# Expert rows gathered into 128 partitions instead of 52, and brought into columns by a product with a selection matrix

## The chip, the cores and the metric

The kernel runs on one core of a Trainium2 chip. The metric is the device time of one execution in microseconds. The kernel before took 1611.14 us (median of three runs, 1608.13 to 1611.4).

## The reference, cut to what matters

One layer of a streaming encoder is computed for 256 prompt frames (with 16 learned ones ahead of them) and 8 x 16 sample frames, all in float32 with 2048 channels: a gated short convolution and a diagonal state-space mixer, merged, an output projection, and then a mixture of experts, to which the change belongs. 384 tokens reach it; each picks one of four groups and in it two of eight experts, so there are 768 choices over 32 experts, 24 each on average.

```
def hier_moe(v, w_coarse, w_fine, w_gate, w_up, w_down):
    t = v.reshape(-1, D)
    pc = softmax(t @ w_coarse);  pg, gi = top_k(pc, 1)              # one group of 4
    lf_g = (t @ w_fine), the 8 columns of group gi
    vals, ei = top_k(lf_g, 2);   wk = softmax(vals) * pg            # two experts of 8
    gates = sum over the two choices of one_hot(gi * 8 + ei, 32) * wk
    act = silu(t @ w_gate[e]) * (t @ w_up[e]) * gates[:, e]         # 2048 -> 256 per expert
    out = sum over e of act @ w_down[e]                             # 256 -> 2048
```

## The kernel before

The program is written by hand, engine by engine, with semaphores; the order of the instructions of each engine is the order in the code. About the first 960 us are the projections and the two mixers. The expert stage follows, from 965 to 1565 us, and a last normalisation.

Ahead of the expert stage, all tokens' normalised rows stand in a table in device memory (`vbuf`, written by ACT's queue in four parts, counted by `v_out`). PE forms the logits (L1128). DVE (L1727 to 1772) finds each token's experts and its place in each expert's list: `r(12, 14)` holds the place of each choice, `oc` (L1760) is the one-hot of that place over `C` = 52 places, and six products of PE (L1172) turn it into `slots`, which for each of 52 places (partitions) and 32 experts holds the token's row in `vbuf` and its row in the output table. Empty places hold a number far out of bounds. An expert with more than 52 tokens would set a flag and go through a second path at the end, which these inputs don't take.

Then 32 experts run one after the other. Each has 6 MB of weights: gate and up in four blocks of 1 MB, down in two. SP loads a block into one of six buffers (`mraw`) as soon as the block's predecessor is used up. For the four gate and up blocks ACT makes a rounded copy (`mHg`, L802), and DVE the rest (`mLg`, L1776), which frees the buffer. PE's order for one expert `e` is `body` (L1222): transpose the activations of expert e-1 (L1208), multiply expert e's rows by gate and up (L1198), transpose the gathered rows of expert e+1 (L1187), multiply expert e-1's activations by down (L1218). The gathered rows of e+1 are therefore needed in the middle of expert e.

POOL issues the gathers. `gather_e` (L1974) waits for the gather before, copies the indices of expert e out of `slots` (L1976), waits until PE has transposed the expert before, and issues an indirect transfer (L1963) of 52 rows of 8 KB, where rows out of bounds are left out. `scatter_e`, on the same queue behind it, writes the results of an earlier expert into the output table (L1969). Gathers 0 to 2 come ahead of the loop, and each `gather_e(e + 1)` in the loop stands before `scatter_e(e - 2)`.

The transposes of the gathered rows take 16 instructions for an expert, each of which moves 64 (or 68) rows of 128 channels into 64 columns of a bank:

```
n = XS_ if k else CM                       # 64, or 68 for the first of a bank
ins = pe.transpose(PS[:, 2 + b, k * XS_:k * XS_ + n], xg[0:n, c:c + P], ident[0:n, 0:n])
```

ACT copies 52 of each 64 columns out (`xh`, L808), DVE the remainders (`xl`, L1781).

Of the kernel before, what the change touches and what calls it, by code (L numbers as in the profile page):

```python
# [26 lines left out]
U32 = mybir.dt.uint32  # L27
I32 = mybir.dt.int32
ALU = mybir.AluOpType
# [3 lines left out]
P = 128  # L33
# [4 lines left out]
MRAW = 6  # L38
C = 52
CM = 68  # L40
EPS = 1e-6
# [4 lines left out]
FAR = 1 << 20  # L46


def build(nc, ins, outs):
# [33 lines left out]
    with ctx:  # L83
# [169 lines left out]
        iota_c = rt("iota_c", 10560, [P, C])  # L253
        oc = rt("oc", 10784, [P, 2, Q, C])
        etog = rt("etog", 12512, [P, 2, Q, NE, 2])
        etok = etog
# [68 lines left out]
        rdc = sem("rdc")  # L325
        cst = sem("cst")
        es_done, pos_done = sem("es_done"), sem("pos_done")
        oc_done, slp_done = sem("oc_done"), sem("slp_done")
# [587 lines left out]
        def _(pe):  # L916
# [238 lines left out]

            pe.wait_ge(cst, 4)
            pe.wait_ge(es_done, 1)
# [10 lines left out]
            ins.then_inc(pos_done, 1)  # L1168

            pe.wait_ge(oc_done, 1)  # L1170
            for m in range(2 * Q):
# [7 lines left out]
            def xt_(e):  # L1179

                pe.wait_ge(xg_in, e * 16 + 16)
                ge(pe, xl_done, 2 * e)
                for b in range(2):
                    for k in range(UK):
                        n = XS_ if k else CM
                        c = (UK * b + k) * P
                        ins = pe.transpose(PS[:, 2 + b, k * XS_:k * XS_ + n], xg[0:n, c:c + P], ident[0:n, 0:n])  # L1187
                    ins.then_inc(xg_tr, 1)
# [109 lines left out]
        def _(dve):  # L1298
# [427 lines left out]
            iot = lambda n: iota_e[t, 0:n].unsqueeze(1).to_broadcast([TQ, Q, n])  # L1726
            dve.wait_ge(cst, 4)  # L1727
            dve.wait_ge(htr, 4 * NOB)
# [28 lines left out]
            for kk in range(2):  # L1757
                R(TT(ep[t, kk], pos, ek[t, kk], ALU.mult))
            R(dve.tensor_reduce(flat(r(12, 14)), ep[t].rearrange("p k q e -> p (k q) e"), AX.X, ALU.add))
            TT(oc[t].rearrange("p k q c -> p (k q) c"), iota_c[t, :].unsqueeze(1).to_broadcast([TQ, 2 * Q, C]),  # L1760
               flat(r(12, 14)).unsqueeze(2).to_broadcast([TQ, 2 * Q, C]), ALU.is_equal).then_inc(oc_done, 1)
# [5 lines left out]
            dve.nop().then_inc(h_rs, 1)  # L1767

            dve.wait_ge(slp_done, 1)
            R(TS(efar[0:C, :], PS[0:C, 6, 0:2 * NE], 0.0, float(FAR + 1), ALU.is_equal, ALU.mult))  # L1770
# [120 lines left out]
        def _(pool):  # L1891
# [47 lines left out]
            for q, (src, _) in enumerate(XR):  # L1939
# [13 lines left out]
                      allow_small_or_imprecise_dtypes=True).then_inc(cst, 1)  # L1953
            pool.wait_ge(cst, 3)
            pool.affine_select(out=lst[:, :], in_=one[:, :], compare_op=ALU.is_gt, fill=0.0, base=0,
# [4 lines left out]

            def gather(s):
                pool.nop().then_inc(pl, 1)
                pool.indirect_dma_start(out=xg[0:C, :], out_offset=None, in_=vbuf[:, :],  # L1963
                                        in_offset=bass.IndirectOffsetOnAxis(ap=idg[0:C, 0:1], axis=0),
                                        bounds_check=TN - 1, oob_is_err=False).then_inc(s, 16)
# [8 lines left out]
            def gather_e(e):  # L1974
                ge(pool, xg_in, e * 16)
                pool.tensor_copy(idg[0:C, :], slots[0:C, e, 0:1]).then_inc(ix_done, 1)  # L1976
                pool.wait_ge(ix_done, e + 1)
                ge(pool, xg_tr, e * 2)
                gather(xg_in)

# [7 lines left out]
            pool.wait_ge(xgz, 1)  # L1988
            pool.wait_ge(sl_done, 1)
            pool.wait_ge(v_out, 16 * NOB)  # L1990
            gather_e(0)
            gather_e(1)
            gather_e(2)
            with pool.Fori(2, NE - 1) as e:
                gather_e(e + 1)
                scatter_e(e - 2)
# [6 lines left out]
            with pool.If(over > 0):  # L2003
                pool.wait_ge(tab_ok, 16)
                pool.wait_ge(rt_done, 1)
                for q in range(Q):
                    for kk in range(2):
                        pool.indirect_dma_start(
                            out=tab[:, :], out_offset=bass.IndirectOffsetOnAxis(ap=trow[0:TQ, q, kk:kk + 1], axis=0),
                            in_=tval[0:TQ, q, kk, :], in_offset=None, bounds_check=C * NITEM - 1,  # L2010
                            oob_is_err=False).then_inc(sc_out, 16)
                pool.wait_ge(osl_in, 16)
                with pool.Fori(0, (MORE - 1) * NE) as n:
                    pool.tensor_copy(idg[0:C, :], oslots[0:C, n + NE, 0:1]).then_inc(o_ix, 1)
                    pool.tensor_copy(ids[0:C, :], oslots[0:C, n + NE, 3:4]).then_inc(o_ix, 1)
                    pool.tensor_copy(scl[0:C, :].bitcast(U32), oslots[0:C, n + NE, 1:3]).then_inc(o_ix, 1)
                    pool.wait_ge(o_ix, n * 3 + 3)
                    gather(o_x)
                    pool.wait_ge(o_ye, n + 2)
                    scatter(o_y)  # L2020
                    pool.wait_ge(o_y, n * 16 + 16)
# [29 lines left out]
```

## Time and profile before

| | |
|---|---|
| three runs | 1611.4, 1611.14, 1608.13 us; median 1611.14 |
| the profiled execution | 1611.62 us, span 1609.5 us |
| PE busy | 1488.7 us, 92% of the span |
| DVE, ACT, POOL busy | 938.8, 681.5, 419.2 us |
| read from device memory | 336.89 MB, 222 GB/s over the span |
| transfer engines, by slices of 40 us | mostly two to four tenths busy until 960 us, nine tenths and more from 1006 to 1530 |
| largest piece of the chain in the expert stage | landing of the up weights, 21% of the span |

The profile is one execution. A busy share says how long an engine had work in hand, not whether that work set the end; the chain of waits says the latter. Matmuls overlap, so the duration of one is longer than the step from one to the next; where many stand in a row, the step is what counts.

### The profile page before, as it was taken

The numbers are of one execution on the slowest core, as the hardware profiler recorded it, in microseconds if no ns is written. First come the engines' busy times: TensorE is split into PE (matmuls) and PEld (weight loads), VectorE is DVE, ScalarE is ACT, GpSimd is POOL, SyncE is SP. The second block draws the span as 40 slices with busy tenths as digits, with TensorE's granted clock in tenths as the row PEclk, the third lists the DMA queues.
The fourth block names the chain that finished last, engine by engine and source line by source line (L and its number), as shares of the span: only waits on it lengthen the run. The fifth ranks groups of instructions, "written<-read, shape, count | busy, mean of one in ns | idle before, by whom it ended". The sixth has DMA issues, their size and how long they took to land.

```text
span 1609.5 us, 20267 instructions
## 1 busy us (share of the span) xinstructions
PE 1488.7 (92%) x7374; PEld 1173.8 (73%) x7374; DVE 938.8 (58%) x1231; ACT 681.5 (42%) x662; POOL 419.2 (26%) x560
## 2 busy tenths in 40 slices
PE   5989899999999999999999994999999998999893
PEld 4979799989999999999988883555455454445441
DVE  4649648989678344332354337766656566656634
ACT  5233232233232233222232235666666666666641
POOL 1278999944960000000000002111111111111100
PEclk9999899999999999999999997999999999999996
DMA  7424233343433346334443426999999999999955
GB/s 195 113 64 132 79 105 105 105 133 105 131 105 111 125 138 207 121 123 130 130 143 139 150 99 242 350 395 374 377 380 374 375 375 373 375 370 382 366 203 235
DMA packets 167231, 343.50 MB, mean 213 GB/s; under 512 B 25442, under 2 KB 112674, under 8 KB 155256
## 3 DMA queue, kind: packets, MB, share of 16 engines
q1 hardware_dynamic: 154672, 321.80, 57.1%
q0 software_dynamic: 5632, 15.96, 2.7%
q10 hardware_dynamic: 6872, 4.99, 1.0%
q8 instruction: 37, 0.61, 0.2%
q14 instruction: 18, 0.15, 0.0%
HBM read 336.89 MB, written 20.50 MB: 222 GB/s over the span
## 4 chain that ended last, share of the span: by engine, by line
PE 62%; DMA 23%; DVE 8%; ACT 5%; issue 2%; ACTq 0%; POOL 0%; DVEq 0%; SPq 0%; POOLq 0%
PE PS L987 43%; DMA mraw_b<-w_up 21%; PE PS L1110 8%; DVE mLg L1776 4%; ACT mHg L802 3%; PE PS L1218 3%; PE PS L1198 2%; PE PS L1004 1%; PE PS L948 1%; PE PS L1016 1%; DMA vbuf<-xt 1%; PE PS L969 1%; DVE spL L1306 1%; PE PS L1187 1%; ACT sq L630 0%
## 5 line engine op out<-in xcount | busy, mean ns | idle before, releaser
L987 PE MATMUL PS<-uHL,spH 128*128 128x384 f32 (+1 forms) x1984 | 520.7, 344 | 3.3 <-DVE CT L1558 2.3
L1306 DVE TENSOR_TENSOR spL<-raw,spH 128x2048 fp32r<-128x2048 f32 x100 | 235.5, 2355 | 288.2 <-ACT spH L600 286.8
L987 PEld LDWEIGHTS PS<-uHL,spH 128*128 128x128 f32 x1984 | 363.5, 189 | 17.7 <-issue 15.0
L600 ACT ACTIVATE spH<-raw 128x2048 fp32r<-128x2048 f32 x100 | 191.4, 1914 | 394.4 <-PE PS L987 298.9
L987 PE MATMUL PS<-uHL,spL 128*128 128x384 f32 (+1 forms) x992 | 338.6, 341 | 0.0
L1198 PE MATMUL PS<-mHg,xT 128*128 128x512 f32 x512 | 213.3, 417 | 34.9 <-DVE mLg L1776 34.9
L1218 PE MATMUL PS<-mraw_b,aT 128*68 128x512 f32 x512 | 226.6, 595 | 2.1 <-ACT aT L815 2.0
L1776 DVE TENSOR_TENSOR mLg<-mraw_b,mHg 128x2048 fp32r<-128x2048 f32 x64 | 146.3, 2292 | 126.3 <-ACT mHg L802 126.3
L1198 PE MATMUL PS<-mLg,xT 128*64 128x512 f32 x512 | 208.1, 406 | 0.0
L987 PEld LDWEIGHTS PS<-uHL,spL 128*128 128x128 f32 x992 | 188.7, 190 | 0.0
L1776 DVE TENSOR_TENSOR mLg<-mraw_a,mHg 128x2048 fp32r<-128x2048 f32 x64 | 143.9, 2288 | 68.3 <-ACT mHg L802 67.9
L1198 PEld LDWEIGHTS PS<-mHg,xT 128*128 128x128 f32 x512 | 101.1, 198 | 92.1 <-DVE mLg L1776 44.7
L1218 PEld LDWEIGHTS PS<-mraw_b,aT 128*68 128x68 f32 x512 | 69.1, 140 | 134.1 <-issue 129.3
L802 ACT ACTIVATE mHg<-mraw_b 128x2048 fp32r<-128x2048 f32 x64 | 121.9, 1910 | 101.9 <-DMA mraw_b<-w_gate 57.5
L802 ACT ACTIVATE mHg<-mraw_a 128x2048 fp32r<-128x2048 f32 x64 | 119.1, 1906 | 27.3 <-PE PS L1198 25.7
L987 PE MATMUL PS<-tHL,spH 128*128 128x384 f32 x512 | 130.2, 335 | 0.0
L1969 POOL DMA_INDIRECT ybuf<-yo,ids x32 | 30.4, 950 | 301.1 <-ACT yo L821 293.2
L1110 PE MATMUL PS<-spH,mHL 128*128 128x512 f32 x384 | 98.8, 393 | 1.1 <-DVE spL L1306 1.1
L987 PEld LDWEIGHTS PS<-tHL,spH 128*128 128x128 f32 x512 | 92.5, 188 | 0.6 <-issue 0.6
L1198 PEld LDWEIGHTS PS<-mLg,xT 128*64 128x64 f32 x512 | 71.7, 140 | 21.2
L987 PE MATMUL PS<-tHL,spL 128*128 128x384 f32 x256 | 85.7, 335 | 0.0
L1110 PEld LDWEIGHTS PS<-spH,mHL 128*128 128x128 f32 x384 | 71.2, 188 | 15.9 <-issue 1.5
(326 smaller groups left out, 1667.6 us busy)
## 6 DMA issues: line engine op xcount, KB each, us to landing
raw<-w_in SPq DMA_DIRECT2D x64, 1024.0 KB, 5.7
mraw_b<-w_down SPq DMA_DIRECT2D x64, 1024.0 KB, 11.8
mraw_a<-w_gate SPq DMA_DIRECT2D x32, 1024.0 KB, 12.0
mraw_a<-w_up SPq DMA_DIRECT2D x32, 1024.0 KB, 12.5
mraw_b<-w_gate SPq DMA_DIRECT2D x32, 1024.0 KB, 13.2
mraw_b<-w_up SPq DMA_DIRECT2D x32, 1024.0 KB, 13.4
raw<-w_o SPq DMA_DIRECT2D x16, 1024.0 KB, 5.0
raw<-w_conv_out SPq DMA_DIRECT2D x8, 1024.0 KB, 5.5
```

The source lines that it names most:

```text
L600: act.activation(spH[:, s, :], raw[:, s, :], ACT.Copy).then_inc(hi_done, 1)
L802: act.activation(mHg[:, i, :], mraw[i], ACT.Copy).then_inc(mhi, 1)
L948: ins = pe.matmul(PS[:, B_X + k % 4, c0:c0 + n], xt[0:n, i, k * P:(k + 1) * P], dg[0:n, i, 0:n], start=True, stop=True, skip_group_check=True)
L969: ins = pe.matmul(PS[:, m, 0:T], PT[w][:, n, c + m * P:c + (m + 1) * P], uHL[:, a, k, :], start=k == 0 and (w, a) == (0, 0), stop=k == KD ...
L987: ins = pe.matmul(PS[:, b + m, 0:rhs.shape[3]], PT[w][:, s, k * UW + m * P:k * UW + (m + 1) * P], rhs[:, a, k0 + k, :], start=first and k ...
L1004: pe.matmul(PS[:, b, 0:T], BT[32 * s:32 * s + 32, ft, c, :], xs[32 * s:32 * s + 32, ft, :], start=True, stop=True).then_inc(bu_done, 1)
L1110: ins = pe.matmul(PS[:, b + q, :], mHL[:, a, 4 * kk + k, q * P:(q + 1) * P], PT[w][:, w_s, k * OW:(k + 1) * OW], start=kk == 0 and k == 0 ...
L1198: ins = pe.matmul(PS[0:m, 0, 0:2 * DE], xT[:, half * UK + k, 0:m], MG[w][:, 2 * half:2 * half + 2, k * DE:(k + 1) * DE], start=half == 0 a ...
L1218: ins = pe.matmul(PS[0:CM, 4 + c, :], aT[:, k, :], mraw[4 + k][:, c * 512:(c + 1) * 512], start=k == 0, stop=k == 1)
L1306: dve.tensor_tensor(spL[:, s, :], raw[:, s, :], spH[:, s, :].bitcast(F32), ALU.subtract).then_inc(lo_done, 1)
L1776: TT(mLg[:, i, :], mraw[i], mHg[:, i, :].bitcast(F32), ALU.subtract).then_inc(mlo, 1)
L1969: pool.indirect_dma_start(out=ybuf[:, :], out_offset=bass.IndirectOffsetOnAxis(ap=ids[0:C, 0:1], axis=0), in_=yo[0:C, :], in_offset=None, ...
```

## The change

Each expert's rows are gathered by an indirect transfer over all 128 partitions instead of 52. The place of a choice decides the partition: place c goes to partition 8 * (c mod 16) + c // 16, so each group of eight partitions has four places in use at most (64 places, of which 52 are allowed). For this, POOL builds a second row of numbers (`iota_g`) and DVE a second one-hot (`ocg`, over 128 partitions, ahead of `oc`); six more products of PE turn it into `slotg`, the index of each partition and expert, with two more operations of DVE. POOL's first three gathers wait for `slotg` and no longer for `slots`. The scatter still uses `slots` and 52 partitions.

The 16 transposes of an expert become 16 ordinary float32 products. Their weights are all 128 partitions of `xg` by 128 channels; what moves is `sel`, a matrix of 128 x 64 with a single one in each column, which puts the used partitions into the order of the places. ACT and DVE read the same 52 columns as before. `sel` is copied from the identity matrix by POOL.

```diff
--- before.py
+++ after.py
@@ -37,6 +37,7 @@
 MRAW = 6
 C = 52
+CG = 4
 CM = 68
@@ -252,6 +253,11 @@
         iota_c = rt("iota_c", 10560, [P, C])
         oc = rt("oc", 10784, [P, 2, Q, C])
+        ocg = at("ocg", a_ct, [P, 2, Q, P])
+        iota_g = at("iota_g", a_ct + 8 * Q * P, [P, P])
+        slotg = at("slotg", a_k + 1152 + KD * P * 4 + 512, [P, NE], U32)
+        sel = at("sel", a_k + 1152 + KD * P * 4 + 1024, [P, CG, P // 8])
+        assert a_k + 1152 + KD * P * 4 + 1024 + CG * P // 2 <= a_ct and 24 * Q * 4 <= 512 and CG * P // 8 >= C
         etog = rt("etog", 12512, [P, 2, Q, NE, 2])
@@ -324,6 +330,7 @@
         rdc = sem("rdc")
         cst = sem("cst")
+        ocg_done, slpg_done, slg_done, sel_done = sem("ocg_done"), sem("slpg_done"), sem("slg_done"), sem("sel_done")
         es_done, pos_done = sem("es_done"), sem("pos_done")
@@ -1153,7 +1160,7 @@
 
 
-            pe.wait_ge(cst, 4)
+            pe.wait_ge(cst, 5)
             pe.wait_ge(es_done, 1)
@@ -1167,6 +1174,11 @@
             ins.then_inc(pos_done, 1)
 
+            pe.wait_ge(ocg_done, 1)
+            for m in range(2 * Q):
+                ins = pe.matmul(PS[:, 5, 0:NE], ocg[0:TQ, m // Q, m % Q, :], etok[0:TQ, m // Q, m % Q, :, 0],
+                                start=m == 0, stop=m == 2 * Q - 1)
+            ins.then_inc(slpg_done, 1)
             pe.wait_ge(oc_done, 1)
@@ -1180,11 +1192,14 @@
                 pe.wait_ge(xg_in, e * 16 + 16)
                 ge(pe, xl_done, 2 * e)
+                if isinstance(e, int) and e == 0:
+                    pe.wait_ge(sel_done, 1)
                 for b in range(2):
                     for k in range(UK):
-                        n = XS_ if k else CM
                         c = (UK * b + k) * P
-                        ins = pe.transpose(PS[:, 2 + b, k * XS_:k * XS_ + n], xg[0:n, c:c + P], ident[0:n, 0:n])
+                        ins = pe.matmul(PS[:, 2 + b, k * XS_:(k + 1) * XS_], xg[:, c:c + P],
+                                        sel.rearrange("p j g -> p (j g)"), start=True, stop=True,
+                                        skip_group_check=True)
                     ins.then_inc(xg_tr, 1)
@@ -1724,7 +1739,7 @@
             flat = lambda ap: ap.rearrange("p a q -> p (a q)")
             iot = lambda n: iota_e[t, 0:n].unsqueeze(1).to_broadcast([TQ, Q, n])
-            dve.wait_ge(cst, 4)
+            dve.wait_ge(cst, 5)
             dve.wait_ge(htr, 4 * NOB)
@@ -1757,6 +1772,8 @@
                 R(TT(ep[t, kk], pos, ek[t, kk], ALU.mult))
             R(dve.tensor_reduce(flat(r(12, 14)), ep[t].rearrange("p k q e -> p (k q) e"), AX.X, ALU.add))
+            TT(ocg[t].rearrange("p k q c -> p (k q) c"), iota_g[t, :].unsqueeze(1).to_broadcast([TQ, 2 * Q, P]),
+               flat(r(12, 14)).unsqueeze(2).to_broadcast([TQ, 2 * Q, P]), ALU.is_equal).then_inc(ocg_done, 1)
             TT(oc[t].rearrange("p k q c -> p (k q) c"), iota_c[t, :].unsqueeze(1).to_broadcast([TQ, 2 * Q, C]),
@@ -1766,6 +1783,11 @@
             dve.nop().then_inc(h_rs, 1)
 
+            dve.wait_ge(slpg_done, 1)
+            R(TS(efar[:, 0:NE], PS[:, 5, 0:NE], 0.0, float(FAR + 1), ALU.is_equal, ALU.mult))
+            R(dve.scalar_tensor_tensor(out=slotg[:, :], in0=PS[:, 5, 0:NE], scalar=-1.0, in1=efar[:, 0:NE],
+                                       op0=ALU.add, op1=ALU.add))
+            dve.nop().then_inc(slg_done, 1)
             dve.wait_ge(slp_done, 1)
@@ -1951,17 +1973,20 @@
             pool.iota(iota_c[:, :], pattern=[[1, C]], base=0, channel_multiplier=0,
                       allow_small_or_imprecise_dtypes=True).then_inc(cst, 1)
-            pool.wait_ge(cst, 3)
+            pool.iota(iota_g[:, :], pattern=[[1, P // 8], [P // 8, 8]], base=0, channel_multiplier=0,
+                      allow_small_or_imprecise_dtypes=True).then_inc(cst, 1)
+            pool.tensor_copy(sel[:, :, :], ident[:, :].rearrange("p (g j) -> p j g", j=8)[:, 0:CG, :]).then_inc(sel_done, 1)
+            pool.wait_ge(cst, 4)
             pool.affine_select(out=lst[:, :], in_=one[:, :], compare_op=ALU.is_gt, fill=0.0, base=0,
                                pattern=[[1, P]], channel_multiplier=-1).then_inc(cst, 1)
             pool.wait_ge(htr, 4 * NOB)
             for x in (act_[:, :], aT[:, :, C:], xT[:, :, C:XL].bitcast(F32), xT[:, :, XL + C:].bitcast(F32)):
                 pool.memset(x, 0.0).then_inc(pad_done, 1)
 
-            def gather(s):
+            def gather(s, n):
                 pool.nop().then_inc(pl, 1)
-                pool.indirect_dma_start(out=xg[0:C, :], out_offset=None, in_=vbuf[:, :],
-                                        in_offset=bass.IndirectOffsetOnAxis(ap=idg[0:C, 0:1], axis=0),
+                pool.indirect_dma_start(out=xg[0:n, :], out_offset=None, in_=vbuf[:, :],
+                                        in_offset=bass.IndirectOffsetOnAxis(ap=idg[0:n, 0:1], axis=0),
                                         bounds_check=TN - 1, oob_is_err=False).then_inc(s, 16)
@@ -1973,10 +1998,10 @@
             def gather_e(e):
                 ge(pool, xg_in, e * 16)
-                pool.tensor_copy(idg[0:C, :], slots[0:C, e, 0:1]).then_inc(ix_done, 1)
+                pool.tensor_copy(idg[:, :], slotg[:, bass.ds(e, 1)]).then_inc(ix_done, 1)
                 pool.wait_ge(ix_done, e + 1)
                 ge(pool, xg_tr, e * 2)
-                gather(xg_in)
+                gather(xg_in, P)
 
@@ -1986,11 +2011,12 @@
 
             pool.wait_ge(xgz, 1)
-            pool.wait_ge(sl_done, 1)
+            pool.wait_ge(slg_done, 1)
             pool.wait_ge(v_out, 16 * NOB)
             gather_e(0)
             gather_e(1)
             gather_e(2)
+            pool.wait_ge(sl_done, 1)
             with pool.Fori(2, NE - 1) as e:
@@ -2015,7 +2041,7 @@
                     pool.tensor_copy(scl[0:C, :].bitcast(U32), oslots[0:C, n + NE, 1:3]).then_inc(o_ix, 1)
                     pool.wait_ge(o_ix, n * 3 + 3)
-                    gather(o_x)
+                    gather(o_x, C)
                     pool.wait_ge(o_ye, n + 2)
```

## Rows read from the trace of the kernel before

**Rows 1.** Stretches: length, busy us of PE, PEld, DVE, ACT, POOL; clock, DMA, GB/s.

```profile
940.00:970.00 30.00, 27.99 (x159) 24.07 (x157) 8.40 (x11) 11.69 (x21) 1.92 (x8) 1.00 0.21 83
977.00:1006.00 29.00, 14.45 (x79) 10.50 (x77) 21.40 (x50) 11.15 (x15) 8.16 (x6) 0.68 0.50 177
1018.00:1531.40 513.40, 478.42 (x1917) 257.50 (x1915) 321.76 (x233) 336.37 (x320) 72.28 (x115) 0.98 0.99 375
```

**Rows 2.** The chain in mid-stage, in order of time: start us, us, what.

```profile
1133.97 13.88 DMA mraw_b<-w_up
...
1147.87 1.93 ACT mHg L802
...
1149.82 2.30 DVE mLg L1776
```

**Rows 3.** The same chain: one early piece, and the stage's last experts.

```profile
1018.15 1.42 PE PS L1187 x16
...
1531.37 1.42 PE PS L1187 x16
1532.79 7.01 PE PS L1218 x16
1539.80 0.12 PE PS L1208 x2
1539.93 7.42 PE PS L1198 x32
```

**Rows 4.** The line of the gathered rows' transposes: operation, count, ns min/median/max, shapes.

```profile
L1187 PEld LDWEIGHTS PS<-ident,xg x512: 134/139/222, 989.2 to 1532.5; 64*128 64x128 f32 x149, 68*128 68x128 f32 x22
L1187 PE MATMUL PS<-ident,xg x512: 222/223/377, 989.2 to 1532.6; 64*128 64x64 f32 x149, 68*128 68x68 f32 x22
```

**Rows 5.** PE's weight loads in order of time, three stretches: start us, us, line.

```profile
18.48 1.89 PEld L948 LDWEIGHTS PS<-dg,xt 16*128 16x128 f32 x8 [0.61 <-DVE sm L1417]
...
30.44 1.06 PEld L948 LDWEIGHTS PS<-dg,xt 16*128 16x128 f32 x8 [0.27 <-DVE uHL L1501]
...
965.76 2.76 PEld L1128 LDWEIGHTS PS<-wr,hT 128*128 128x128 f32 x24
```

**Rows 6.** Transfer queues (packets, MB, share), and issues with us to landing.

```profile
q0 software_dynamic: 5632, 15.96, 2.7%
...
xt<-x_prompt POOLq DMA_DIRECT2D x2, 1024.0 KB, 8.0
...
xg<-vbuf,idg POOLq DMA_INDIRECT x32, 7.7
...
tab<-farc POOLq DMA_DIRECT2D x1, 208.0 KB, 6.3
```

**Rows 7.** The start of the expert stage in order of time, POOL's index copies last.

```profile
972.54 0.36 DVE L1748 TENSOR_TENSOR ek<-iota_e,rs 128x192 f32<-128x192 f32 x1
...
975.25 0.48 DVE L1760 TENSOR_TENSOR oc<-iota_c,rs 128x312 f32<-128x312 f32 x1
...
977.74 4.47 DVE L1776 TENSOR_TENSOR mLg<-mraw_a,mHg 128x2048 fp32r<-128x2048 f32 x2
...
978.96 3.30 POOL L1976 COPY idg<-slots 52x1 uint32<-52x1 uint32 x1 [9.50 <-DMA vbuf<-xt]
...
983.32 1.08 POOL L1963 DMA_INDIRECT xg<-vbuf,idg  x1 [1.06 <-issue]
...
989.15 2.56 PE L1187 MATMUL PS<-ident,xg 68*128 68x68 f32 x16 [11.84 <-DMA xg<-vbuf,idg]
...
1004.20 2.99 POOL L1963 DMA_INDIRECT xg<-vbuf,idg  x1 [6.34 <-PE PS L1187]
...
L1976 POOL COPY idg<-slots x32: 177/193/3297, 979.0 to 1511.1; 52x1 uint32 x29, 52x1 uint32<-52x1 uint32 x3
```

## Prediction

> **What bounds the kernel now.** The change lies in the expert stage, so I read the stretch first, then the chain in it, then the rows of the edited lines. The stretch from the third expert's transposes (1018) to the last one's (1531.4) lasts 513.4 us; in it the DMA engines are 0.99 busy and PE 478 of 513 us [rows 1]. The reader is to see two resources close to full, and ask which one waits. The chain answers: in its middle it turns round and round through one landing of an expert's last weight block (13.88 us), ACT's copy of it (1.93), DVE's subtraction (2.30), and the next load of that buffer [rows 2]. No PE piece stands in it. At the end, where nothing is left to load, the same view shows PE alone: transposes 1.42, down products 7.01, two act transposes 0.12, gate and up 7.42 [rows 3]. That sums to 15.97 us, PE's own price of an expert. The starts 1018.15 and 1531.37 of the same line are 29 experts apart: (1531.37 - 1018.15) / 29 = 17.70 us per expert. So transfers set 17.70, PE needs 15.97, and PE has 1.73 us of slack in each expert, 50 us over the 29. What is added to PE costs nothing until that slack is used up, and then all of it.
>
> **The transposes.** Now there are 16 instructions an expert (512 over 32), each with one weight load of 64 or 68 rows by 128 columns [rows 4]; 1.42 / 16 = 0.089 us each. The new form is an ordinary float32 product: 128 rows of xg are the weights, 64 columns of the selection matrix move. Such products stand in the trace: L1128 multiplies 128x128 weights by 36 columns, and its 12 products show as 24 weight loads in 2.76 us [rows 5], so a float32 product is two instructions, and the step, at a granted clock of 1.00 [rows 1], is (2.76 - 0.19) / 23 = 0.112 us (0.19 is one load's own time). L948, with 128 moving columns in three products of four, has 8 loads in 1.06 us, (1.06 - 0.19) / 7 = 0.124 [rows 5]. 36 and 128 columns enclose our 64 and hardly differ: the loading of 128 weight columns sets the step, not the moving side. So an expert's 16 products become 32 instructions of 0.112 = 3.58 us, +2.16. Bounds: 32 x 0.089 = 2.85 (+1.4, if they stepped like transposes) and 32 x 0.124 = 3.97 (+2.6). I take +2.16, from the row nearest in form.
>
> PE then needs 15.97 + 2.16 = 18.13 us an expert, more than the 17.70 of the transfers. The engine that hid the edit becomes the bound. From the third expert on there are 30 groups of products before the end: 30 x 2.16 = 64.8 us, less the slack of 29 x 1.73 = 50.2: **+14.6 us**. I assume that PE then no longer waits: the transfers' 17.70 was measured with full queues, where most of a landing is waiting, and at 18.13 they run a little emptier. If some waits stay, each adds: up to 10 us more.
>
> **The gather.** 52 rows become 128, of which on average 24 carry tokens (768 choices over 32 experts). Rows out of bounds move nothing: the software queue's 15.96 MB [rows 6] are the valid rows (twice 768 of 8 KB, 12.6 MB) and the loads of xt2 and tab (3.4 MB). So the bytes stay. Its share, 2.7% of 16 engines over 1609.5 us, is 695 us of engine time [rows 6], or 0.357 us a row of 8 KB. Even spread: 24 x 0.357 / 16 = 0.54 us an expert on each engine. On six engines it would be 1.43. What an even spread can give back is the idle part of the engines, 1% of 17.70, or 0.2 us an expert, and PE at 18.13 stands above it: I count zero. In the steady stretch the landing (7.7 us median, 9.5 at most [rows 6]) fits between one expert's products and the next one's, 18.13 - 3.58 = 14.5 us, and POOL's scatter behind it on the same queue waits for ACT anyway. The price of describing 128 rows for an indirect transfer is not in the trace. Direct loads from POOL land in 8.0 us with 128 rows and in 6.3 with 52 (tab, a fifth of the bytes) [rows 6], so I take no extra; the far end is the whole landing scaled, 7.7 x 128 / 52 = 19 us, which would no longer fit.
>
> **The start of the stage.** Here nothing hides a delay, since transfers wait for buffers that PE, ACT and DVE free. DVE gains ocg ahead of oc: 768 elements; oc's 312 take 0.48 and ek's 192 0.36 [rows 7], so about 0.95 us. PE gains 12 instructions of about 0.11, 1.3 us, while it is idle, and DVE two operations of some 0.2. The slots for the gather then stand at 975.25 + 0.95 + 1.5 (PE with its first latency) + 0.8 (DVE with the waits between) = 978.5, still ahead of the landing of vbuf, which ends POOL's wait at 978.96 [rows 7]: covered, with 0.5 us to spare. Behind it DVE's wait moves oc's slots and the two subtractions (4.47 us from 977.74 [rows 7]) some 2.2 us later; their next need, the second expert's loads, has room. POOL's index copy takes 3.30 us where it meets those subtractions against a median of 0.19 us elsewhere [rows 7]. It would now run ahead of them, up to -3.1 us; but then the gather's own issue meets them, and an issue beside a subtraction took 2.99 instead of 1.00 us [rows 7], and with two in a row it may win nothing. Between -3.1 and +1 I take -0.5. The first expert's products run at the low clock: the granted clock is 0.68 of full over this stretch, partly at 1.2 GHz [rows 1], and its transposes took 2.56 against 1.42 us [rows 3, 7]. By the same ratio 3.58 becomes 6.45: +3.9 (bounds +1.0 at the warm step, +4.5 at 0.22 us, the slowest step of L948 [rows 5]). The second expert's extra 2.16 lies in PE's wait for DVE. POOL's new iota and copy of sel run at 964 to 967, before L1128 ends and frees POOL's next wait. Start: **+3.4 us**.
>
> **Sum.** 14.6 + 3.4 = +18.0. The profiled execution took 1611.62 us (span 1609.5), 0.5 above the median of the three runs, 1611.14; 1611.14 + 18.0 = 1629.
>
> **Rivals.** (1) The cheap product: if a product of 64 columns cost less, PE would stay below the transfers. For it speaks that 64 moving columns alone would be an eighth of what 512 cost in the down products, 7.01 / 16 = 0.44 us an instruction [rows 3]; against it stands L1128's 0.112 with only 36. The mechanism in this kernel: at the transposes' step of 0.089 us 32 instructions are 2.85 us, PE's expert 17.4, the transfers stay the bound at 17.70 or gain up to 0.2 by the even spread (-6 us), and the start costs +1 to +2: 1607. It decides below (17.70 - 15.97 + 1.42) / 32 = 0.098 us an instruction. The Trainium skill, in TensorE: Matmul & The Clock Gate, section Back-to-back issue gap, gives about 81 ns for each pair of load and product at 128 columns, and would have it so; this trace's float32 rows disagree, 112 ns. Chance 0.05.
> (2) The rows pile up: gathered rows may not be spread over the transfer engines by groups of eight. If they land on half of the engines, always the same, the fullest carries four rows of an expert's 24 instead of 1.5: 2.5 x 0.357 = 0.9 us, the transfers' expert 18.6, above PE's: another 29 x 0.47 = 14 us: 1643. The trace of before cannot tell, since its views do not name the engine. The Trainium skill, in DMA: Bandwidth & Descriptors, section The descriptor swizzle, says that a transfer of 128 partitions puts partitions 0 to 3 and 32 to 35 on one engine and so on by fours, by which the filled places of each eight would fall on every second engine; no row here shows it. Chance 0.12.
> (3) The waits are not absorbed: PE's waits come in lumps, and all 30 x 2.16 appear: 1611 + 65 + 3 = 1679. Against it stands the chain, which has no PE piece between 1134 and 1152 [rows 2]. Chance 0.04.
> (4) The gather lands late, 19 us after its issue: 19 - 14.5 = 4.5 us an expert, some 1765. Chance 0.02.
> (5) The change does what it says and the transfers were the only bound: the even spread alone, 1605. It needs PE below 17.7, so it is inside (1).
>
> **From cases to numbers.** Forecast as worked out, 1629: 0.77. Its own range is 1618 (products +1.9 each, start 0) to 1639 (10 us of waits left). With (2) taken in, 1617 to 1643 holds about 8 in 10 and more. This kernel's measurement tells 0.2% (3.2 us) from no change. Faster: most of (1), 0.04. Same: the rest of (1) and the forecast's far end, 0.03. Slower: 0.93.
>
> **What would show it.** Right: the products' line has 1024 instructions and 3.6 us an expert; the chain in the middle of the stage is PE pieces that sum to 18.1 us; the share of the DMA engines falls below 0.98; the starts of two experts' products are 18.1 to 18.4 us apart. Wrong: weight landings still in the chain at 17.7 us (then 1 or 2), PE waiting for xg (then 4), or 512 instructions in the products' line. A gather landing under 7 us with an unchanged total would show that the spread works and pays nothing.

## The result, and the profile after

The changed kernel took 1628.92 us (median of four runs, 1625.64 to 1630.05); the kernel before, run beside it, 1611.27 (1608.13 to 1615.27). The ratio is 1.0105, 95% interval [1.0078, 1.0132]: slower. The profiled execution took 1630.05 us with a span of 1628.0, 18.5 us over the span before.

The page of the changed kernel, cut to busy times, the software queue and the bytes read:

```profile
PE 1541.9 (95%) x7898; PEld 1249.0 (77%) x7898; DVE 943.4 (58%) x1234; ACT 679.6 (42%) x662; POOL 419.0 (26%) x562
...
q0 software_dynamic: 7680, 15.96, 2.6%
...
HBM read 356.81 MB, written 20.50 MB: 232 GB/s over the span
```

The steady stretch, from the third expert's products to the last one's (columns as in [rows 1]):

```profile
1025.86:1546.20 520.34, 520.34 (x2382) 321.92 (x2381) 321.78 (x233) 334.51 (x320) 69.68 (x115) 1.00 0.99 370
```

PE is busy in all of it, at a granted clock of 1.00; it was busy 478 of 513 us [rows 1]. 520.34 / 29 = 17.94 us an expert, where it was 17.70. The chain in mid-stage now shows who sets this:

```profile
1133.50 3.52 PE PS L1200 x32
1137.02 6.87 PE PS L1233 x16
1143.89 0.12 PE PS L1223 x2
1144.02 7.42 PE PS L1213 x32
1151.44 3.52 PE PS L1200 x32
```

Where a landing, ACT's copy and DVE's subtraction stood [rows 2], there are four PE pieces that sum to 3.52 + 6.87 + 0.12 + 7.42 = 17.93 us: products, down, act transposes, gate and up. The products' tile, in instructions (ns min/median/max) and in landings of the gather:

```profile
L1200 PEld LDWEIGHTS PS<-sel,xg x1024: 188/192/333, 991.3 to 1549.3; 128*128 128x128 f32 x171
L1200 PE MATMUL PS<-sel,xg x1024: 222/275/474, 991.3 to 1549.4; 128*128 128x64 f32 x171
...
DMA to landing us min/median/max: 4.3/7.5/11.9
```

1024 instructions where there were 512 [rows 4], and landings of 7.5 us in the median where they were 7.7 [rows 6]. Last, the start of the stage in order of time, beside [rows 7]:

```profile
973.47 0.96 DVE L1775 TENSOR_TENSOR ocg<-iota_g,rs 128x768 f32<-128x768 f32 x1
...
974.48 2.77 PE L1179 MATMUL PS<-etog,ocg 128*128 128x32 f32 x12 [2.52 <-DVE ocg L1775]
...
977.88 0.19 POOL L2001 COPY idg<-slotg 128x1 uint32<-128x1 uint32 x1 [10.19 <-DVEq L1790]
...
979.13 4.47 DVE L1798 TENSOR_TENSOR mLg<-mraw_a,mHg 128x2048 fp32r<-128x2048 f32 x2
979.33 5.26 POOL L1988 DMA_INDIRECT xg<-vbuf,idg  x1 [1.25 <-issue]
...
991.32 7.09 PE L1200 MATMUL PS<-sel,xg 128*128 128x64 f32 x32 [12.61 <-DMA xg<-vbuf,idg]
```

The index of the first gather is copied in 0.19 us (3.30 before), but the gather's issue now lies beside DVE's two subtractions and takes 5.26 us (1.08 before); the first products start at 991.32 instead of 989.15, and take 7.09 us instead of 2.56.

Where the 18.5 us of the span come from, by the starts of the products' (before: transposes') line: what precedes the stage came 1.8 us earlier in this execution. The third expert's products start 7.7 us later, so the stage's start costs 9.5. From there to the last expert's it is 520.3 against 513.2 us, +7.0 by the unrounded starts. From the last expert's to the end it is 81.9 against 78.1, +3.8: 2.0 of it in the last products, 1.7 in a last down product that ran 8.79 us instead of 7.10. Sum: -1.8 + 9.5 + 7.0 + 3.8 = 18.5. The 1.7 us can't be charged to the change: in the fourteen profiled executions of this document the last down product is as long in nine, six of them without the products, and short in five, one of them the changed kernel with another start (at 8.79 us the granted clock over it is 0.81, at 7.10 it is 1.00).

### The profile page after: what moved, and what is told of

Its sections match the earlier page's. It is cut to its first block, busy times and chain, and to the rows that moved or that the text cites. A ratio compares the mean times of both kernels' runs of the same rounds, so it can differ in the third digit from the quotient of the medians.

```text
span 1628.0 us, 21351 instructions
## 1 busy us (share of the span) xinstructions
PE 1541.9 (95%) x7898; PEld 1249.0 (77%) x7898; DVE 943.4 (58%) x1234; ACT 679.6 (42%) x662; POOL 419.0 (26%) x562
## 3 DMA queue, kind: packets, MB, share of 16 engines
q0 software_dynamic: 7680, 15.96, 2.6%
HBM read 356.81 MB, written 20.50 MB: 232 GB/s over the span
## 4 chain that ended last, share of the span: by engine, by line
PE 91%; DVE 3%; ACT 2%; DMA 1%; issue 1%; ACTq 0%; DVEq 0%; SPq 0%; POOL 0%; POOLq 0%
PE PS L994 42%; PE PS L1213 15%; PE PS L1233 14%; PE PS L1117 8%; PE PS L1200 7%; PE PS L1011 1%; PE PS L955 1%; PE PS L1023 1%; DMA xg<-vbuf,idg 1%; PE PS L976 1%; PE PS L1135 1%; DVE spL L1321 1%; ACT sq L637 0%; ACT spH L607 0%; DMA yk<-ybuf 0%
## 5 line engine op out<-in xcount | busy, mean ns | idle before, releaser
L1213 PE MATMUL PS<-mHg,xT 128*128 128x512 f32 x512 | 206.1, 403 | 0.0
L1213 PE MATMUL PS<-mLg,xT 128*64 128x512 f32 x512 | 203.3, 397 | 0.0
L1200 PEld LDWEIGHTS PS<-sel,xg 128*128 128x128 f32 x1024 | 122.6, 196 | 17.2 <-DMA xg<-vbuf,idg 12.8
L1200 PE MATMUL PS<-sel,xg 128*128 128x64 f32 x1024 | 121.3, 278 | 12.6 <-DMA xg<-vbuf,idg 12.6
L1988 POOL DMA_INDIRECT xg<-vbuf,idg x32 | 38.1, 1192 | 246.8 <-PE PS L1200 221.0
```

The costliest lines, as they stand in the source:

```text
L1200: ins = pe.matmul(PS[:, 2 + b, k * XS_:(k + 1) * XS_], xg[:, c:c + P], sel.rearrange("p j g -> p (j g)"), start=True, stop=True, skip_grou ...
L1213: ins = pe.matmul(PS[0:m, 0, 0:2 * DE], xT[:, half * UK + k, 0:m], MG[w][:, 2 * half:2 * half + 2, k * DE:(k + 1) * DE], start=half == 0 a ...
L1988: pool.indirect_dma_start(out=xg[0:n, :], out_offset=None, in_=vbuf[:, :], in_offset=bass.IndirectOffsetOnAxis(ap=idg[0:n, 0:1], axis=0), ...
```

## The experiments

Each was run in turns with the kernel before on one chip; the ratio is to those runs of before. "Steady" is the time between the third and the last expert's start of the gathered rows' line, divided by 29; it is read from one profiled execution of each kernel.

### One part alone: the products

The kernel before, its gather of 52 rows untouched, with products of 128 partitions by 64 columns of the identity:

```diff
- ins = pe.transpose(PS[:, 2 + b, k * XS_:k * XS_ + n], xg[0:n, c:c + P], ident[0:n, 0:n])
+ ins = pe.matmul(PS[:, 2 + b, k * XS_:(k + 1) * XS_], xg[:, c:c + P], ident[:, 0:XS_], ...)
```

> The kernel before with one edit: the 16 transposes of an expert become 16 float32 products of 128 partitions by 64 columns of the identity; the gather stays at 52 partitions. Theory (PE's price is all of the steady loss): the products' line has 1024 instructions, the starts of two experts' products stand 17.9 us apart throughout, the chain in the middle of the stage is PE alone, and the time is 1611 + 9 (29 x 0.24 and the last group) + 2 to 5 at the start = 1622 to 1626. Rival (the loss comes from the gather over 128 partitions): transfers stay the bound at 17.7, 1611 to 1615.

Measured: 1624.77 us, ratio 1.0092 [1.0068, 1.0115]. Its chain in mid-stage:

```profile
1128.52 3.52 PE PS L1186 x32
1132.04 6.87 PE PS L1218 x16
1139.03 7.42 PE PS L1198 x32
1146.46 3.52 PE PS L1186 x32
```

The same pieces to within 0.01 us, 17.93 us an expert. So the products alone make PE the bound, and account for most of the change's time; the spread gather takes nothing off it.

### The other part alone: the spread gather

The changed kernel with the old 16 transposes of the first 64 partitions (the rows in the other 64 are left out of the computation):

```diff
- ins = pe.matmul(PS[:, 2 + b, k * XS_:(k + 1) * XS_], xg[:, c:c + P], sel.rearrange("p j g -> p (j g)"), ...)
+ ins = pe.transpose(PS[:, 2 + b, k * XS_:k * XS_ + n], xg[0:n, c:c + P], ident[0:n, 0:n])
```

> The changed kernel with the old 16 transposes, of the first 64 partitions only, so that the rows in the other 64 are left out of the computation; the gather is that of the change, over 128 partitions. Theory: PE is back at 15.97 us an expert, the chain shows weight landings again, and of the change's loss only the start remains, about +5: 1608 to 1617, the lower end if the even spread frees the transfers a little (0.2 us an expert). Rival 2 (rows pile up on half of the transfer engines): 18.6 us an expert, 1635 to 1645. Rival (the spread saves much that PE's new price hides): below 1603.

Measured: 1609.31 us, ratio 0.9986 [0.9977, 0.9996]. The steady stretch and the chain:

```profile
1020.40:1525.70 505.30, 472.52 (x1916) 253.88 (x1914) 322.05 (x234) 336.46 (x320) 75.80 (x115) 0.99 1.00 382
```

```profile
1133.98 14.38 DMA mraw_b<-w_up
1148.38 1.92 ACT mHg L809
1150.33 2.30 DVE mLg L1797
```

The landing of the up weights is back in the chain and PE has slack again, but the stretch is 505.30 / 29 = 17.42 us an expert, 0.28 less than before: 8 us. They hardly show in the total, because this run has the changed kernel's late start (third expert at 1020.4 instead of 1018.0) and a slow last down product. The 14 us that rival (2) put on rows piled up on half the engines don't appear; and the spread gather, its places and its 128 partitions taken together, does pay where transfers are the bound.

### A dose: the transposes made twice

```diff
- for k in range(UK):
+ for k in list(range(UK)) * 2:
```

> The kernel before with each expert's 16 transposes made twice over (the same data into the same place): PE's price goes from 15.97 to 17.39 us an expert, still below 17.70. Theory (PE's waits of 1.73 us an expert are slack and take it up): +1.4 at the end, +0 to 3 at the start, up to 3 for waits that do not match: 1613 to 1618. Rival 3 (waits come in lumps and are not absorbed): 1611 + 31 x 1.42 = 1655.

Measured: 1625.0 us, ratio 1.0085 [1.0064, 1.0105]: a miss. Three pieces of the chain, then four stretches, two of transposes alone and the down products behind each (the eighth figure is the granted clock):

```profile
1156.00 7.42 PE PS L1198 x32
1163.42 3.00 PE PS L1187 x32
1166.41 8.71 PE PS L1218 x16
```

```profile
1055.90:1059.00 3.10, 3.10 (x32) 2.35 (x31) 3.10 (x2) 1.84 (x4) 0.00 (x0) 1.00 0.97 385
1059.30:1066.40 7.10, 7.10 (x21) 2.46 (x19) 5.82 (x6) 4.71 (x4) 1.21 (x2) 1.00 0.99 372
1091.00:1094.00 3.00, 3.00 (x30) 2.25 (x29) 3.00 (x2) 1.84 (x4) 0.00 (x0) 1.00 1.04 406
1094.10:1102.90 8.80, 8.80 (x23) 2.92 (x22) 6.83 (x7) 4.78 (x4) 1.20 (x2) 0.81 0.96 368
```

PE is the bound here too, at 7.42 + 3.00 + 7.01 + 0.12 = 17.55 us an expert where the clock holds, and nothing waits for transfers. But in 8 of the 30 experts the down products take 8.71 us instead of 7.01: the granted clock over such a stretch is 0.81, part of it at 1.2 GHz, after 3.0 us in which PE did transposes alone. 8 x 1.7 = 13.6 us. Seven of the eight lie in the steady stretch, which is 7.8 us longer than before's; without them it would be some 4 us shorter. The rest is a third expert that starts 3.1 us later and an end 3.3 us longer, with the eighth in it. The changed kernel's 3.5 us of products have no such effect in the steady stretch: its clock is 1.00. The Trainium skill, in TensorE: Matmul & The Clock Gate, section Part 4: PE-mode transpose, says that work in transpose mode does not count as a busy PE does; eight rounds of these thirty agree, in the other 22 the clock held, and the changed kernel's ordinary products are the contrast.

### The same dose as ordinary products

Before, with seven products of the new form (1.54 us) ahead of an expert's 16 transposes:

```diff
+ for k in range(UK - 1):
+     pe.matmul(PS[:, 2, k * XS_:(k + 1) * XS_], xg[:, k * P:(k + 1) * P], ident[:, 0:XS_], ...)
```

> The kernel before, with seven products of the new form (128 partitions of xg by 64 columns of the identity, results overwritten) ahead of an expert's 16 transposes. Theory (PE has slack, and what made the doubled transposes dear was the clock, not the transfers): 7 x 2 x 0.110 = 1.54 us, PE 15.97 + 1.54 = 17.5, under the transfers' 17.70; no long down products; intervals 17.5 to 17.75, 1609 to 1615. Rival A (the transfers are disturbed by any PE work of 1.5 us in this place): as the doubled transposes, 1622 to 1627. Rival B (PE's slack can't be used at all): 30 x 1.54 = 46 us, some 1656.

Measured: 1620.69 us, ratio 1.0061 [1.0049, 1.0073]: a miss, over what I expected and under the transposes' time. The steady stretch:

```profile
1020.50:1537.50 517.00, 511.62 (x2322) 301.30 (x2322) 321.38 (x233) 338.00 (x319) 68.18 (x115) 1.00 1.00 373
```

The clock is 1.00 and no steady down product is long, as the theory had it. But 517.00 / 29 = 17.83 us: for the first half of the stage the experts step at PE's own 17.50, then single waits for weights come in, and the mean is over both PE's 17.5 and the transfers' 17.70. Slack that is nearly used up is not free: the stretch grew by 3.8 us. The rest of the 9 us: the third expert starts 2.5 us later, and the end, again with a slow last down product, is 2.1 us longer.

### The start: two subtractions moved

DVE's first two subtractions go behind the small operations that follow them; the same edit in the changed kernel, in the kernel before, and (below) in others:

```diff
- for i in range(2):
-     mlo_(0, i)
  dve.wait_ge(a_in_, QX + 1)
  ...
  dve.nop().then_inc(etg_done, 1)
+ for i in range(2):
+     mlo_(0, i)
  xl(0)
```

In the changed kernel:

> The changed kernel with DVE's first two subtractions (4.47 us) moved behind its small operations, just ahead of the remainders of the first expert's rows. Theory of the start (those subtractions hold POOL while it issues the first gather: 5.26 us for the issue, 11.95 to landing): the issue takes about 1 us, the landing about 6, the first products start 6 us earlier, and the time falls by 4 to 6 us, 1623 to 1625. Rival (128 rows take that long to describe, whatever DVE does): issue and landing stay, 1629.

Measured: 1620.12 us, ratio 1.0052 [1.0034, 1.0071] (the change alone: 1.0105).

```profile
979.60 0.19 POOL L2001 COPY idg<-slotg 128x1 uint32<-128x1 uint32 x1 [10.21 <-DVEq L1790]
...
981.04 1.11 POOL L1988 DMA_INDIRECT xg<-vbuf,idg  x1 [1.25 <-issue]
...
985.25 7.09 PE L1200 MATMUL PS<-sel,xg 128*128 128x64 f32 x32 [4.83 <-DMA xg<-vbuf,idg]
...
985.49 4.49 DVE L1798 TENSOR_TENSOR mLg<-mraw_a,mHg 128x2048 fp32r<-128x2048 f32 x2 [0.15 <-DVE etog L1836]
```

With the subtractions at 985.49 the issue takes 1.11 us and the rows land 4.2 us after it begins, instead of 12.0. The first products start 6.1 us earlier, the third expert's 7.1, and the last down product ran at 7.08 us. Steady it is still 17.94. So the late start came from the subtractions beside the gather's issue. Of the 7.8 us between 12.0 and 4.2, 4.2 lie in the issue itself; the other 3.6 lie in the landing behind it, and why that was slower too is not shown.

In the kernel before, where they held the index copy:

> The kernel before, with DVE's first two subtractions (4.47 us) behind the small operations that follow them, so that POOL's first index copy (3.30 us) runs free of them. Theory: the copy takes 0.2 us, the first transposes start some 3 us earlier, and the end follows by 2 to 3 us: 1608 to 1610. Rival: the later subtractions hold the first weight buffers, the transfers start later by as much, no gain: 1611 to 1613.

Measured: 1606.89 us, ratio 0.9971 [0.996, 0.9982].

```profile
978.60 0.18 POOL L1976 COPY idg<-slots 52x1 uint32<-52x1 uint32 x1 [9.48 <-DMA vbuf<-xt]
...
979.84 1.08 POOL L1963 DMA_INDIRECT xg<-vbuf,idg  x1 [1.06 <-issue]
...
983.21 4.49 DVE L1776 TENSOR_TENSOR mLg<-mraw_a,mHg 128x2048 fp32r<-128x2048 f32 x2
...
983.99 2.56 PE L1187 MATMUL PS<-ident,xg 68*128 68x68 f32 x16 [7.02 <-DMA xg<-vbuf,idg]
```

0.18 instead of 3.30 us for the copy, first transposes at 983.99 instead of 989.15 [rows 7]; the gain of 4.4 us is over the 2 to 3 that I expected.

### How the gather is described: 64 or 128 partitions

If the spread pays where PE has slack, it should be had without the products: places spread over the first 64 partitions (place c to partition 4 * (c mod 16) + c // 16), gather of 64 rows, and the old transposes with a permutation in place of the identity.

```diff
- gather(xg_in, P)
+ gather(xg_in, XL)                                      # XL = 64
- ins = pe.matmul(PS[:, 2 + b, ...], xg[:, c:c + P], sel.rearrange("p j g -> p (j g)"), ...)
+ ins = pe.transpose(PS[:, 2 + b, ...], xg[0:n, c:c + P], sel[0:n, 0:n])
```

> The changed kernel's idea at the old price on PE: 64 partitions, place c goes to partition 4 * (c mod 16) + c // 16, four places in use in each group of four only for the first experts' worth of rows, so the rows spread over more of the partitions; the transposes take 64 (68) rows and a permutation in place of the identity, so PE has 16 instructions of 0.089 again. Theory (the price on PE is all that the change cost in the steady part; the start costs some 6 us for the gather's issue beside the subtractions): PE 15.97, transfers 17.5 to 17.7, 1607 to 1613, as the run with the spread gather and the old transposes (1609). Rival (gather over more partitions costs in itself, or the permutation is dearer than the identity): 1618 or more. Rival (the spread pays more where all its rows are used): 1600 to 1605.

Measured: 1627.52 us, ratio 1.0096 [1.0083, 1.011]: a miss. The same with the subtractions moved:

> Both: 64 partitions with the permutation, and the two subtractions behind the small operations. Theory: the gather's issue falls from 5.3 to 1.1 us, the first transposes start 6 us earlier than with the subtractions ahead, transfers as before: 1602 to 1606, faster than both kernels. Rival (the start is hidden by the transfers' own rhythm when these are the bound): 1608 to 1611.

Measured: 1625.32 us, ratio 1.0079 [1.0066, 1.0093]: a miss too. Steady stretch and software queue of the first:

```profile
1017.90:1546.70 528.80, 484.07 (x1916) 261.27 (x1914) 324.86 (x234) 336.23 (x320) 72.77 (x115) 0.97 1.00 366
```

```profile
q0 software_dynamic: 5632, 15.96, 2.9%
```

528.80 / 29 = 18.23 us an expert, with PE idle for 45 us of the stretch, and 2.9% for the same bytes that took 2.7% [rows 6]. The transfers had become slower. Since the two differed from the good run of the spread gather in the number of partitions described, and in the order of the places, I next described 128 partitions with the rows where the kernel before had them:

```diff
+ pool.memset(idg[:, :], FAR).then_inc(xgz, 1)           # partitions without a place stay out of bounds
- gather(xg_in)
+ gather(xg_in, P)
```

> The kernel before, with the gather issued over 128 partitions as in the changed kernel, but with the rows where they were: places 0 to 51 in partitions 0 to 51, indices of partitions 52 to 127 out of bounds. Transposes as before. Open is why a steady expert took 17.70 us with the gather of 52 partitions, 17.42 with the spread gather of 128 and the old transposes, and 18.23 with a gather of 64 partitions. Theory (the form of the transfer, over how many partitions it is described, sets how long a gathered row takes beside the weights): rows of 0.31 us, 17.4 an expert, 1605 to 1609. Rival A (what counts is that the 24 rows stand far apart): nothing changes, 17.70, 1610 to 1612. Rival B (128 descriptions cost more than 52): over 1613.

Measured: 1608.0 us, ratio 0.9975 [0.9964, 0.9987], in the range that the theory gave, with a steady figure (below) nearer to rival A's 17.70 than to the theory's 17.4. And the same two lines on the run with 64 spread partitions:

> The run with 64 partitions and the permutation (1627.5), with its gather issued over 128 partitions, of which 64 to 127 are always out of bounds. Theory (the form of the transfer made that run slow): rows of 0.31 us instead of 0.43, 17.4 to 17.7 an expert instead of 18.23, 1608 to 1613 (its start is some 6 us late, as in the run with the old transposes and the spread gather). Rival (its place order made it slow: rows in every fourth partition): 1624 to 1628.

Measured: 1603.51 us, ratio 0.9949 [0.9931, 0.9967], better than the theory's 1608 to 1613. The steady stretches of these two, and of the second the queue and the chain:

```profile
1017.70:1529.10 511.40, 475.88 (x1915) 255.76 (x1914) 323.78 (x234) 336.38 (x320) 77.06 (x115) 0.99 1.00 379
```

```profile
1019.20:1520.60 501.40, 471.36 (x1916) 252.93 (x1914) 321.66 (x234) 336.23 (x320) 76.78 (x115) 1.00 1.00 385
```

```profile
q0 software_dynamic: 7680, 15.96, 2.6%
```

```profile
1131.54 14.67 DMA mraw_b<-w_up
1146.23 1.93 ACT mHg L809
1148.18 2.30 DVE mLg L1797
```

511.40 / 29 = 17.63 (this profile is of that kernel's slowest run) and 501.40 / 29 = 17.29. The only difference between 18.23 and 17.29 is the number of partitions that the transfer describes; the additional ones are all out of bounds. The trace's packet records (start and duration of each 8 KB row on the software queue, which the views above don't print) give the mean duration of a gathered row in the steady stretch. "Four of eight" means that the first four partitions of each group of eight hold places, "four of four" that all of each group of four do:

| gather | places | a row, us | steady, us | time, us |
|---|---|---|---|---|
| 52 partitions (before) | one after another | 0.38 | 17.70 | 1611.3 |
| 64 | four of four | 0.44 | 18.23 | 1627.5 |
| 128 | one after another | 0.32 | 17.63 | 1608.0 |
| 128 | four of eight (old transposes) | 0.31 | 17.42 | 1609.3 |
| 128 | four of four in the first 64 | 0.32 | 17.29 | 1603.5 |

Scattered rows take 0.31 in all of them. The runs with the subtractions moved are second executions of some of these gathers: 18.23 again over 64 partitions, 17.55 for the unspread gather over 128 and 17.42 for the spread one in the first 64. So a steady figure repeats to about 0.1 us, and by it the last two lines of the table can't be told apart.

From 18.23 to 17.29 the rows themselves are the smaller part. By the same records they take 0.20 us less of an engine's time for each expert, and the weights' own packets 0.63 less: those of 4 KB last 0.178 us in the 64-partition run and 0.171 over 128 (0.173 in the kernel before). A row's duration goes by the form of the transfer, 0.31 to 0.32 over 128 partitions whatever the order. The time goes by both: with the rows one after another, the form alone gave 4 us, and over 128 partitions the spread gave another 4.5. The Trainium skill, in DMA: Bandwidth & Descriptors, section The descriptor swizzle, says that in a transfer of 128 partitions each engine writes to one port of the on-chip memory that is its own; that other forms cross ports and get in each other's way might explain the 64-partition run, but no view names the engine or the port of a packet, and this stays open.

### A version that beats both

The unspread and the spread 128-partition gather, each with the subtractions moved:

> The first of these three, with DVE's first two subtractions behind the small operations that follow them, which alone gave 4 us on the kernel before (1606.9). Theory: the two gains add, 1600 to 1604, faster than both kernels. Rival (no gain by the form of the transfer): 1606 to 1608.

Measured: 1604.95 us, ratio 0.9959 [0.9944, 0.9974], just short of the theory. By the ratios its two parts gave 4.0 and 4.7 us alone; together they give 6.6, less than the sum of 8.7, though the interval of 4 to 9 us holds it.

> The version that the runs point to: rows spread over the first 64 partitions (four places in use in each group of four), gather issued over 128 partitions, transposes of 64 rows with a permutation, and DVE's first two subtractions behind the small operations that follow them. Theory: transfers at 17.3 an expert as in the run without the last edit (1603.5), and the first transposes 5 to 6 us earlier: 1597 to 1600, faster than both kernels and all runs so far. Rival (an earlier start is eaten, as where the same edit on the unspread 128-partition gather took 1608.0 to 1605.0): 1600 to 1602.

Measured: 1598.2 us, ratio 0.9911 [0.9892, 0.9931].

```profile
978.92 0.18 POOL L2002 COPY idg<-slotg 64x1 uint32<-64x1 uint32 x1 [9.75 <-DMA vbuf<-xt]
...
980.06 1.11 POOL L1989 DMA_INDIRECT xg<-vbuf,idg  x1 [0.96 <-POOL idg L2002]
...
983.92 2.55 PE L1201 MATMUL PS<-sel,xg 68*128 68x68 f32 x16 [5.56 <-DMA xg<-vbuf,idg]
```

This kernel keeps the change's idea (spread rows, gather over 128 partitions) and drops its products: some 14 us under the kernel before and 31 under the changed one.

## Why the prediction was right, and where its terms were off

**The mechanism held.** PE passed from slack to bound, the weight landings left the chain, and nothing waited for the gather: steady 17.94 us, and the products alone gave the same in the first experiment. That the forecast of 1629 came out to 0.1 us is luck: the steady term was 5.6 us too high, the start 6.1 too low, and two pieces that no term names, -1.8 us ahead of the stage and +1.7 in the last down product, cancel too.

**The product's price** was 3.58 us and measured 3.52 (0.110 an instruction). The addition was put at 2.16 and is 1.96, because the down piece behind it shrank from 7.01 [rows 3] to 6.87: durations in the chain overlap, and only the sum of a round may be compared, 17.93 against 15.97. Rival (1) needed 0.098 or less an instruction and is refuted.

**The steady term** was +14.6 for 30 groups. Measured: 29 x (17.94 - 17.70) = 7.0 and the last group's 2.0, so 9.0. An error of 0.2 us in PE's expert is 6 us here, since only what exceeds the transfers' 17.70 counts. No waits were left, as assumed: rival (3) is refuted. That slack costs nothing until it is used up holds only in part: with PE at 17.50, under the transfers' 17.70, seven more products of the new form still cost 3.8 us in the steady stretch.

**The start** was +3.4 and measured +9.5. Of its parts, the cold products were sized well (7.09 for the predicted 6.45, against 2.56; the 0.22 us an instruction that I named as a bound is what they took). The step that failed is the -0.5 for POOL's copy and issue: I bounded it by -3.1 and +1 from an issue beside one subtraction, 2.99 us [rows 7]. With two in a row the issue took 5.26 us and the landing came late, which made some +4; moving the subtractions took 6 to 7 us off. The index was not covered either: PE's twelve instructions took 2.77 us where I had put 1.5, and the copy waited for them and DVE, until 977.88, where the landing of `vbuf` at 978.96 [rows 7], taken 1.8 us earlier for this execution, would have let it go some 0.7 us before. The Trainium skill, in SBUF — State Buffer, section Who interferes with whom, says that a DVE instruction with two inputs in on-chip memory contends with a POOL instruction that reads there; the trace agrees, the issue ending 1 us after the second subtraction. That section also infers that a two-input DVE instruction does not hold up the generation of descriptors on POOL; the issue's 5.26 us beside the subtractions, against 1.11 without them, speak against it.

**The gather** was counted at zero and cost zero here, in landing (7.5 us; rival (4) refuted) as in transfers. But "at most 0.2 us an expert" was too little: the spread gather took 0.28 off the transfers' expert, the best form 0.28 and 0.41 in two executions. I had taken a row's duration as given, and it changed (0.38 to 0.31 us); evenly spread, that is 24 x 0.07 / 16 = 0.1 us of an expert, so it is not the whole. Rival (2) took it as given too, and its 14 us didn't appear.

**What would show it:** 1024 instructions and a chain of PE pieces came; the starts are 17.94 apart, just under the 18.1 to 18.4 predicted; a share of the DMA engines below 0.98 didn't (0.99): an engine that PE holds back stays busy in this view, so the share does not tell which one waits. The chain did.

## What to carry to other kernels

When two resources are both near full, price an edit on each of them, and compare whole rounds of the chain: what the edit gave the transfers (0.28 us an expert) lay under what it took from PE (1.96). Test each half of such a change alone, since the half that pays may be had without the other, here by describing all 128 partitions and leaving the unused ones out of bounds. At the start of a stage look at what two-input DVE work lies beside POOL's copies and issues: moving two instructions was worth some 4 us before the change and, by the starts, some 7 after it.

## What the runs showed of the hardware that was not expected

- The profile's account of bytes read counts a row that is out of bounds: it has 356.81 MB for the changed kernel and 336.89 for the kernel before, and the 19.92 MB between are 32 experts x 76 further partitions x 8 KB. The packets show no such bytes: the software queue moves 15.96 MB in both, and the 2048 further packets (7680 against 5632) are of 4 bytes and 0.009 us each. Whether the bytes are fetched is not shown; the runs with the lowest steady figure have the same account.
- With the places unchanged, a gather described over 128 partitions instead of 64 took 0.32 instead of 0.44 us a row, and the weights' 4 KB packets beside it 0.171 instead of 0.178.
- A run of transposes alone (3.0 us) was followed by a lower granted clock in 8 of 30 experts, 3.5 us of ordinary products in none. The last down product of the stage, behind 2.0 us in which PE waits, shows the lower clock in nine of fourteen profiled executions.
- An indirect issue on POOL took 5.26 us beside two subtractions of DVE, and 1.11 with these moved.
